# X by tiles over numbered stick slots, its loads and merged tile 1 moved up, output projection 1 around the last AV

## What was changed

It does six things, the same in both layers:

- X is laid out tile by tile (`X_TILE`): tile 1 in columns 0 to 4095, tile 2 in 4096 to 8191, tile 3 in 8192 to 12287, tile 4 and tile 0 behind them. Before, each of the 8 channel chunks had all its tokens side by side.
- Stick slots are numbered from the stage's end, so that units len-3, len-2 and len-1 take slots 0, 1 and 2. The two parities of `weights` and `wt` change places.
- SyncE: w_out parts 0 and 1 are issued together, parts 2 and 3 one transpose earlier, and merged 1 ahead of the very last transpose. X 1 follows directly behind that transpose and waits for GpSimd's subtraction of unit len-3 alone; merged 2 stands behind X 1, then X 2, the wait for the last AV, merged 3, X 3, merged 0, X 0, X 4.
- TensorE: the first four blocks of `out_proj(l, 1)` run ahead of the last AV, the other four behind it. The banks are 0, 1, 2, 3 and 5, 6, 7, 4.
- GpSimd: w_branch_sb waits for the AV before the last and for the last two transposes, no longer for the last AV.
- GpSimd: FFN slab 1 is loaded behind slab 0, both after the output projection of tile 2.

The diff, with the places left out that only follow from the new form of `X(a, i)` and `stick(l, u, nq)`:

```diff
+X_TILE = [16384, 0, 4096, 8192, 12288]
...
+        def X(a, i):
+            N = TT[i][1] - TT[i][0]
+            return Xt[:, X_TILE[i] + a * N:X_TILE[i] + a * N + N]
...
-        def stick(u, nq):
-
-            o = u % 3 * 2 * STICK_N
+        def stick(l, u, nq):
+
+            o = (u - len(PLANS[l].units)) % 3 * 2 * STICK_N
...
-            if u % 2 == 1 and hh == 1:
+            if u % 2 == 0 and hh == 1:
                 return FB[0:nq, 2 * WT_N:2 * WT_N + W_N]
-            o = W0 + (u % 2 * 2 + hh) * (W_N // 2)
+            o = W0 + ((u + 1) % 2 * 2 + hh) * (W_N // 2)
...
-            o = u % 2 * WT_N + hh * (WT_N // 2)
+            o = (u + 1) % 2 * WT_N + hh * (WT_N // 2)
...
-                for u in range(units - LAG, units):
+                for u in range(units - LAG, units - 1):
                     att_av(l, u)
...
                 for n in range(8):
+                    if i == 1 and n == 4:
+                        att_av(l, len(PLANS[l].units) - 1)
                     pe.wait_ge(out_in[n // 2], ('out', l, n // 2))
-                    b = next_bank(('out', l, i, n))
+                    b = next_bank(('out', l, i, n), (0, 1, 2, 3, 5, 6, 7, 4)[n] if i == 1 else None)
...
                 out_proj(l, 1)
+                turn[0] = 0
                 last_branch(l)
...
-                pool.wait_ge(mm_done, ('av', l, len(PLANS[l].units) - 1))
+                pool.wait_ge(mm_done, ('av', l, len(PLANS[l].units) - 2))
+                for hh in range(2):
+                    pool.wait_ge(w_turned[1][hh], (l, len(PLANS[l].units) - 1, hh))
...
-                load_ffn_slab(l, 1)
                 pool.wait_ge(mm_done, ('out', l, 2, 7))
                 load_ffn_slab(l, 0)
+                load_ffn_slab(l, 1)
...
-                        if 1 <= late <= 4:
-                            load_out_part(l, late - 1)
+                        if late == 1:
+                            load_out_part(l, 0)
+                            load_out_part(l, 1)
+                        elif late in (2, 3):
+                            load_out_part(l, late)
+                        elif late == 4:
+                            sp.wait_ge(mm_done, ('z', l, len(PLANS[l].steps) - 1))
+                            for q in range(3):
+                                sp.wait_ge(mg_out[q], (l, kept[q::3][-1]))
+                            merged_back(l, 1)
...
-                sp.wait_ge(mm_done, ('z', l, len(PLANS[l].steps) - 1))
-                for q in range(3):
-                    sp.wait_ge(mg_out[q], (l, kept[q::3][-1]))
-                for i in (1, 2):
-                    merged_back(l, i)
-                for s in range(2):
-                    for hh in range(2):
-                        sp.wait_ge(w_turned[(len(units) + s) % 2][hh], (l, len(units) - 2 + s, hh))
                 for i in PLANS[l].tiles:
                     t0, t1 = TT[i]
+                    if i == 1:
+                        sp.wait_ge(pool_done, ('w', l, len(units) - 3, 1))
+                    elif i == 2:
+                        merged_back(l, 2)
+                        sp.wait_ge(pool_done, ('w', l, len(units) - 2, 1))
+                    elif i == 3:
+                        sp.wait_ge(mm_done, ('av', l, len(units) - 1))
+                        merged_back(l, 3)
+                        sp.wait_ge(pool_done, ('w', l, len(units) - 1, 1))
+                    elif i == 0:
+                        merged_back(l, 0)
+                    for s in range(2 if i in (0, 4) else 0):
+                        for hh in range(2):
+                            sp.wait_ge(w_turned[(len(units) + s) % 2][hh], (l, len(units) - 2 + s, hh))
...
-                    e.dma_start(out=X3[:, :, t0:t1], in_=src).then_inc(*x_in[i].event(('again', l), 16))
-                    if i == 2:
-                        sp.wait_ge(mm_done, ('av', l, len(units) - 1))
-                        merged_back(l, 3)
-                        if 0 in PLANS[l].tiles:
-                            merged_back(l, 0)
+                    e.dma_start(out=X3(i), in_=src).then_inc(*x_in[i].event(('again', l), 16))
```

More of the change, by code:

```diff
@@ L757, in squares @@
                     act.wait_ge(dve_done, x_key + (kc if tag[0] == 'n1' or i > 0 else 7,))
-                    e.activation(out=squared(tag, i, kc), in_=X(kc, t0, t1),
+                    e.activation(out=squared(tag, i, kc), in_=X(kc, i),
                                  func=AF.Square).then_inc(*act_done.event(('sq', tag, i, kc)))
@@ L846, in attention @@
                         act.wait_ge(pool_done, ('w', l, u - 3, 1))
-                    e.activation(out=stick(u, nq)[:, :, 1 + k0:1 + k1], in_=z, func=AF.Sigmoid,
+                    e.activation(out=stick(l, u, nq)[:, :, 1 + k0:1 + k1], in_=z, func=AF.Sigmoid,
                                  scale=-1.0).then_inc(*act_done.event(('keep', l, s)))
@@ L994, in scaled_h @@
                 for kc in kcs:
-                    e.scalar_tensor_tensor(out=H(kc, t0, t1), in0=X(kc, t0, t1), scalar=PRM[:, gcol + kc:gcol + kc + 1],
+                    e.scalar_tensor_tensor(out=H(kc, t0, t1), in0=X(kc, i), scalar=PRM[:, gcol + kc:gcol + kc + 1],
                                            in1=scale_of(tag, i), op0=ALU.mult,
@@ L1038, in attention @@
                         dve.wait_ge(act_done, ('keep', l, s_last[u]))
-                        left = stick(u, nq)[:, hh, 1:n + 1]
+                        left = stick(l, u, nq)[:, hh, 1:n + 1]
                         e.tensor_tensor_scan(out=left, data0=left,
@@ L1074, in out_proj @@
                     dve.wait_ge(x_in[i], ('again', l))
-                    e.tensor_tensor(out=X(n, t0, t1), in0=X(n, t0, t1), in1=PS(b, 0, t1 - t0),
+                    e.tensor_tensor(out=X(n, i), in0=X(n, i), in1=PS(b, 0, t1 - t0),
                                     op=ALU.add).then_inc(*dve_done.event(('x1', l, i, n)))
@@ L1221, in attention @@
                             pool.wait_ge(w_turned[u % 2][hh], (l, u - 2, hh))
-                        e.tensor_tensor(out=weights(u, hh, nq)[:, 0:n], in0=stick(u, nq)[:, hh, 0:n],
-                                        in1=stick(u, nq)[:, hh, 1:n + 1],
+                        e.tensor_tensor(out=weights(u, hh, nq)[:, 0:n], in0=stick(l, u, nq)[:, hh, 0:n],
+                                        in1=stick(l, u, nq)[:, hh, 1:n + 1],
                                         op=ALU.subtract).then_inc(*pool_done.event(('w', l, u, hh)))
@@ L1332, in _ @@
                 src = meta_d if i == 0 else xT_d[:, t0:t1]
-                e.dma_start(out=X3[:, :, t0:t1],
+                e.dma_start(out=X3(i),
                             in_=src.rearrange("(k p) t -> p k t", p=128)).then_inc(*x_in[i].event('x', 16))
@@ L1339, in _ @@
                         sp.wait_ge(dve_done, ('x2', l - 1, 5, i, 7))
-                        e.dma_start(out=xs_d[:, :, t0:t1], in_=X3[:, :, t0:t1]).then_inc(*x_spilled[i].event(l, 16))
+                        e.dma_start(out=xs_d[:, :, t0:t1], in_=X3(i)).then_inc(*x_spilled[i].event(l, 16))
                 sp.wait_ge(dve_done, ('h1', l, 4, 7))
```

16 lines of the change are left out of this document (8 added, 8 removed).

## The computation

```python
proj = rms_norm(x, norm1_g) @ w_in                       # q, k, v, u, gate_pre
z = q . k / 8; keep = 1 - sigmoid(z), strictly causal    # 8 heads of 64
w[t, s] = sigmoid(z[t, s]) * prod(keep[t, j] for s < j < t)
s = w @ v
merged = g_pool * (a @ w_branch_pool) + g_sb * (s @ w_branch_sb)
x = x + merged @ w_out                                   # "x1"
x = x + (silu(gt) * up) @ w_ffn_out                      # of rms_norm(x) @ w_ffn_in, "x2"
```

## Baseline

| | us |
|---|---|
| median of 3 runs | 2197.7 (2190.92 to 2200.77) |
| the profiled execution | 2188.45 |
| span of its slowest core (core 6) | 2186.6 |
| spans of its eight cores | 2169.8 to 2186.6 |
| TensorE busy (core 6) | 1962.4 (90%) |
| VectorE, ScalarE, GpSimd busy | 1233.6, 778.4, 650.0 |
| moved by DMA | 222.86 MB, mean 102 GB/s |

### One profiled run, no edit

One profiled execution on the slowest core, in us unless ns is written; L12 is line 12 of the kernel. 1 busy time (PEld: TensorE's weight loads), 2 busy tenths in 40 slices (PEclk: granted clock), 3 DMA queues, 4 the chain that ended last, 5 costly groups with the idle time before them and its releaser, 6 DMA issues.

```text
span 2186.6 us, 34453 instructions; the slowest of 8 cores (2169.8 to 2186.6 us)
## 1 busy us (share of the span) xinstructions
PE 1962.4 (90%) x12360; PEld 893.7 (41%) x12360; DVE 1233.6 (56%) x1241; ACT 778.4 (36%) x1285; POOL 650.0 (30%) x413
## 2 busy tenths in 40 slices
PE   4679898899479999999999898999939899999997
PEld 1334443344234444444444344444424344444443
DVE  2347576898356434343354675999945644343355
ACT  3346654555032111111254567655513211111134
POOL 1046466677320000000001564886742000000000
PEclk9889998999699999999999999999969999999999
DMA  9435487798890727605026555887789033033013
GB/s 207 76 62 99 78 152 126 129 164 155 200 219 4 94 37 101 86 12 77 26 91 109 86 96 108 181 166 164 150 191 235 6 59 58 2 58 52 7 39 116
DMA packets 413844, 222.86 MB, mean 102 GB/s; under 512 B 328496, under 2 KB 381872, under 8 KB 413360
## 3 DMA queue, kind: packets, MB, share of 16 engines
q1 hardware_dynamic: 369312, 151.31, 31.8%
q0 software_dynamic: 44368, 69.36, 21.2%
HBM read 187.15 MB, written 33.59 MB: 101 GB/s over the span
## 4 chain that ended last, share of the span: by engine, by line
PE 79%; DMA 6%; issue 4%; DVE 3%; SPq 3%; ACT 3%; POOL 0%; DVEq 0%; ACTq 0%; POOLq 0%
PE psb L658 26%; PE psb L688 14%; PE psb L436 6%; PE psb L533 5%; PE psb L554 5%; PE psb L424 5%; PE psb L640 4%; PE psb L517 4%; DMA X<-xT 3%; PE psb L490 3%; PE psb L540 3%; PE psb L563 2%; SPq L1358 2%; PE psb L402 1%; DMA X<-x_spill 1%
## 5 line engine op out<-in xcount | busy, mean ns | idle before, releaser
L1041 DVE TENSOR_TENSOR_SCAN X<-X,psb 128x656 f32<-128x656 f32 (+16 forms) x264 | 617.6, 2372 | 115.8 <-ACT X L847 115.3
L658 PE MATMUL psb<-H,MIX 128*128 128x512 bf16 x2816 | 619.6, 380 | 3.7 <-DVE H L995 3.7
L1222 POOL TENSOR_TENSOR X<-X 128x272 bf16<-128x272 f32 (+16 forms) x198 | 389.9, 1972 | 331.2 <-DVE X L1041 278.3
L658 PEld LDWEIGHTS psb<-H,MIX 128*128 128x128 bf16 x2816 | 275.2, 98 | 335.5 <-issue 6.4
L1089 DVE TENSOR_TENSOR MIX<-FB,psb 128x512 bf16<-128x512 f32 x176 | 120.8, 687 | 428.8 <-PE psb L658 428.5
L916 ACT ACTIVATE FB<-psb 128x512 f32<-128x512 f32 (+2 forms) x182 | 106.3, 585 | 706.3 <-PE psb L658 673.7
L688 PE MATMUL psb<-MIX 128*128 128x512 bf16 (+1 forms) x1584 | 318.7, 357 | 8.4 <-DVE MIX L1089 8.4
L847 ACT ACTIVATE X<-psb 128x800 f32<-128x800 f32 (+10 forms) x356 | 288.6, 834 | 69.1 <-PE psb L490 46.2
L1111 DVE TENSOR_TENSOR X<-X,psb 128x512 f32<-128x512 f32 (+1 forms) x390 | 260.2, 680 | 61.2 <-PE psb L688 59.4
L1242 POOL DMA_DIRECT2D MIX<-w_ffn_in x24 | 21.5, 900 | 675.0 <-PE psb L688 582.4
L688 PEld LDWEIGHTS psb<-MIX 128*128 128x128 bf16 x1584 | 142.7, 98 | 176.9 <-issue 12.6
(11 more groups left out here) (118 smaller groups left out, 1469.3 us busy)
## 6 DMA issues: line engine op xcount, KB each, us to landing
MIX<-w_ffn_in POOLq DMA_DIRECT2D x20, 1024.0 KB, 14.4
X<-xT SPq DMA_DIRECT2D x8, 2048.0 KB, 28.3
WB<-w_gates POOLq DMA_DIRECT2D x16, 768.0 KB, 8.9
WB<-w_gates_bf SPq DMA_DIRECT2D x16, 768.0 KB, 5.1
MIX<-w_ffn_out POOLq DMA_DIRECT2D x10, 1024.0 KB, 23.0
x_spill<-X SPq DMA_DIRECT2D x4, 2048.0 KB, 8.1
X<-x_spill SPq DMA_DIRECT2D x4, 2048.0 KB, 28.8
MIX<-merged SPq DMA_DIRECT2D x6, 1024.0 KB, 19.5
```

The costliest lines, as they stand in the source:

```text
L658: ins = e.matmul(PS(b[gu], 0, N), lhsT=MIX[:, o_:o_ + 128], rhs=H(kc, t0, t1), start=kc == 0, stop=kc == 7)
L1041: e.tensor_tensor_scan(out=left, data0=left, data1=PS(7, 0, 1, 0, nq).to_broadcast([nq, n]), initial=1.0, op0=ALU.mult, op1=ALU.add).then_ ...
L1222: e.tensor_tensor(out=weights(u, hh, nq)[:, 0:n], in0=stick(u, nq)[:, hh, 0:n], in1=stick(u, nq)[:, hh, 1:n + 1], op=ALU.subtract).then_in ...
```

## Forecast, written ahead of the run

The prediction took the stretch where the attention ends to be bound by DMA. Core 1, then the slowest, gains 3.7 + 4.9 = 8.6 us; the span falls by 10.6 us, to a median of 2187.1 us, range 2178 to 2196.

## Measured

The edit hardly moved the run time (-0.39%).

The changed kernel takes 2188.8 us in the median, 0.9961 of the time before [0.9943, 0.998]: 8.6 us less (4.4 to 12.5) when the ratio is taken of 2197.7. That figure is the median of the first three runs of the kernel before; the median of its ten runs is 2195.9. The time lies inside the predicted range, 1.7 us above the forecast; the gain of 0.39% counts as within 0.5%, to which I had given 0.46. The profiled execution took 2189.4 us.

The account below looks back on a forecast made before the run.

Parts of the forecast that it names:

- T is 5.0 later: T is the landing of the last turned weights; merged 1 ahead of the last transpose delays it 5.0 us in both layers.
- the rival of 8.6: Merged 1 delays the last transpose by 8.6 us instead of 5.0; total 2194.3 us; chance 0.18.
- Output projection 1 starts 6.7 / 5.4 sooner and ends 5.4 / 4.2 sooner: Merged 1 lands sooner, so output projection 1 starts at 1623.5 in layer 1 and ends at 1640.9 / 597.9 (layer 1 / 0).
- The AV waits for nothing: Inside output projection 1, the first half covers the wait for the last turned weights and their 5.0 us delay.
- X 1 lands 12.8 / 14.0 us behind T and "leaves the path": The load of X tile 1 lands at 1639.1 / 597.6 (layer 1 / 0), before output projection 1 is through.
- The branch matrix lands 16.5 / 20.1 us behind its issue and decides: Issued after the last turned weights, it lands at 1643.0 / 603.9 (layer 1 / 0) and sets the start of `last_branch`.
- `last_branch` starts 4.9 / 3.7 us sooner: On core 6 it starts with the branch matrix's landing, at 1643.0 instead of 1647.91 / 603.9 instead of 607.58 (layer 1 / 0).
- The slab order gives 3.2 us on core 6 and 0 on core 1: At layer 1's FFN start, slab 0 issued first removes a 3.75 us wait on core 6; core 1 has no such gap.
- Core 1 becomes the slowest, 10.6 us in all: Core 6 gains 11.8 us to 2174.8, core 1 gains 8.6 to 2176.0; the span falls by 10.6 us.
- the term of layer 1: The gain at the start of `last_branch` in layer 1: 4.9 us.
- The first rival: The branch matrix lands in under 14 us, so output projection 1's end decides, 7.0 / 9.7 us sooner; 2179.7 us; chance 0.28.
- The starved queue: The branch matrix, sharing engines with X 1 and X 2, takes over 21.4 / 23.8 us (layer 1 / 0); 2214.5 us; chance 0.06.

Follow-up runs that it names:

- d1: The changed kernel with the last AV ahead of the whole of output projection 1 again; ratio 0.9959 to the kernel before.
- b2: The changed kernel with layer 1 reading X from the input instead of the spilled copy (output not the reference's); ratio 0.9943 to the kernel before.
- d2: The changed kernel with the spilled X at a row pitch of 8704 bytes instead of 8256; ratio 0.9948 to the kernel before.
- c1: The changed kernel with the spilled X laid out tile by tile, rows of 16 KB instead of 2 KB; 2180.2 us, ratio 0.9939 to the kernel before.
- a2: The changed kernel with the branch matrix issued behind the last AV again; ratio 1.0035 to the kernel before.
- b3: The changed kernel with the branch matrix issued at the AV before the last, not waiting for the last two transposes; ratio 0.9995 to the kernel before.

## Afterwards

### Why the prediction was right and where it was wrong

By its own steps, changes in us for layer 1 / layer 0, means over the cores:

- **T is 5.0 later**: measured 4.5 / 4.2. Right: merged 1 costs the transpose its own bytes, and the rival of 8.6 falls. Neither the AV nor output projection 2 waits for a DMA on any core.
- **Output projection 1 starts 6.7 / 5.4 sooner and ends 5.4 / 4.2 sooner**: 4.2 / 4.2 and 3.0 / 2.8. The mechanism is right, the gain 1.2 to 2.5 us smaller; the rows of core 6 before were at the long end for merged 1.
- **The AV waits for nothing**: right, on core 3 as on core 6. That the cover was worth nothing (d1) the prediction didn't ask.
- **X 1 lands 12.8 / 14.0 us behind T and "leaves the path"**: 16.6 / 13.5. It does leave the path in both layers, but in layer 1 the time is wrong. I had split the 25.7 us of three transfers by their bytes, as if each ran at the same rate. The spilled tensor is slower: with the input as the source the same load takes 10.4 us (b2), with another pitch 12.6 (d2), with long rows 7.6 (c1). In the kernel before nothing showed it: X 1 was as late in layer 0 as in layer 1 (24.7 and 24.4 us).
- **The branch matrix lands 16.5 / 20.1 us behind its issue and decides**: 19.0 / 16.5. That it decides is right (0.24 us between its landing and `last_branch`, and a2, one for one). Its time is the term that was mis-sized, in both layers and in opposite directions. In layer 1 it was slow because X 1 beside it was: 14.8 in b2, 15.5 in d2, 16.3 in c1.
- **`last_branch` starts 4.9 / 3.7 us sooner**: 0.9 / 3.9. Of the 4.0 us missing in layer 1, 2.5 are the branch matrix; most of the rest is that I measured from core 6, where `last_branch` had started at 55.0, and the mean of the cores was 53.6. In b2 the gain of layer 1 is 5.7 (53.6 - 47.9), so with the input as the source the term would have held. That layer 0 came out right is luck: the matrix was 3.6 us faster than I took it for, and core 6 had been 3.6 us later than the mean (57.1 and 53.5).
- **The slab order gives 3.2 us on core 6 and 0 on core 1**: on core 6 the way from `last_branch` to the first down matmul of layer 1 fell from 73.4 to 70.0; the mean over the cores by 0.9. Right in mechanism and size on core 6 (the sum starts at 1707.7 where the row ends at 1707.17; these 0.5 us have no source). On core 1, where I had counted nothing, it fell by 1.6: the 32 matmuls of `last_branch` took 7.07 us instead of 8.67.
- **Core 1 becomes the slowest, 10.6 us in all**: core 3 is the slowest, 8.6 us measured. The marks of the table hold 5.9 of it (3.9, 0.9, 0.9 and 0.2), the mean of the spans 4.6; the rest lies within the interval. Two cores of one execution were too few to forecast the slowest one.

That the total came within 1.7 us is therefore in part luck: the term of layer 1 was 4.0 us too large, which is half of the measured interval's width, the one of layer 0 held by two errors that cancel, and the marks hold 5.9 us where the ratio gives 8.6. The first rival needed the branch matrix to be covered in all cores; that came about on core 6 in layer 1, where it took 14.0 us, but the mean is over 16 in both layers. The starved queue did not come in the mean, as 19.0 is below its 21.4, but in layer 1 it came on three cores of eight: the branch matrix took 21.5, 24.0 and 23.3 us on cores 0, 3 and 5, and `last_branch` started there at 55.1, 61.4 and 55.7, behind the 53.6 that was the mean before. Core 3 is the slowest core of the profiled execution. I had taken this for a case of all cores or none, and gave it 0.06.

By the Trainium skill (DMA: Bandwidth & Descriptors, Queues, rings and completion order) an engine drains a whole packet of one queue before it turns to the next. By equal bytes this gave 9 to 11 us for the branch matrix, an estimate which no kernel's mean reaches: 11.7 to 13.0 beside the transposes (b3), 14.7 to 20.5 beside X and merged tiles. The matrix is float32 in HBM and bf16 in SBUF, which the profile counts as 1.05 MB; by the 2.1 MB that are read, equal bytes would have given 18 to 22 us (4.2 MB at the rates of the earlier trace rows), which is nearer. No run had it in bf16 in HBM, so that this is the reason is not shown.

### What to carry to other kernels

In a stretch that DMA bounds, list every transfer with the instruction that needs it and move only those whose need comes first: here the exchange of merged 2 and X 1 was what the gain could not do without, while merged 1's new place and the AV's were worth nothing since something else came last. Where an instruction needs two things, compare when each was there: the row of core 3 names X 1, and the branch matrix was what landed last. When a wait is removed by reordering, look at each next candidate on every core and in every layer, and do not split a time that several transfers share by their bytes when their sources differ in layout. A tensor that the kernel itself spills can be laid out as it is read: long rows halved the load, for an edit of three lines (c1).
